# Layer 1 with keys and values ahead of the second queries, wider-spaced heads, and rotary scores as split-float products

**Profiler page.** How to read it: one execution, slowest core, us unless ns; L and a number is a source line. 1 busy time by engine, 2 the same in 40 slices (tenths; PEclk the granted TensorE clock), 3 DMA queues, 4 the chain that set the end, 5 groups by cost and what they waited for, 6 DMA issues and landing times. The chain is left out here.

```text
span 2613.0 us, 31951 instructions
## 1 busy us (share of the span) xinstructions
PE 2508.2 (96%) x12244; PEld 1949.3 (75%) x12244; DVE 1220.3 (47%) x2104; ACT 1043.3 (40%) x1734; POOL 208.4 (8%) x292
## 2 busy tenths in 40 slices
PE   6789999999999999999889999999999999999998
PEld 2456788877777666776777677987888888889886
DVE  1221244445554322352554555567566544444664
ACT  2122333334442222242344344544454544664543
POOL 0000001101110000000112100000010001111200
PEclk9899999999999999999999999999999999999999
DMA  9657633433332666557536445666575566657653
GB/s 337 221 196 253 229 96 108 121 103 105 89 89 89 227 224 218 185 177 244 171 119 188 136 152 171 190 222 186 149 225 176 185 208 207 196 179 233 192 190 131
DMA packets 229383, 464.79 MB, mean 178 GB/s; under 512 B 16618, under 2 KB 41512, under 8 KB 227952
## 3 DMA queue, kind: packets, MB, share of 16 engines
q1 hardware_dynamic: 209104, 394.94, 46.7%
q0 software_dynamic: 20128, 67.81, 8.3%
HBM read 431.92 MB, written 30.77 MB: 177 GB/s over the span
## 5 line engine op out<-in xcount | busy, mean ns | idle before, releaser
L1921 PE MATMUL pp<-w_hi,hT_hi 128*128 128x512 f32 (+3 forms) x2904 | 1182.6, 407 | 28.1 <-DVE w_lo L1360 25.7
L1923 PE MATMUL pp<-w_hi,hT_lo 128*128 128x512 f32 (+3 forms) x2904 | 1123.1, 387 | 0.0
L1922 PE MATMUL pp<-w_lo,hT_hi 128*128 128x512 f32 (+3 forms) x2904 | 1121.3, 386 | 0.0
L1360 DVE TENSOR_TENSOR w_lo<-raw,w_hi 128x1024 fp32r<-128x1024 f32 (+4 forms) x570 | 672.1, 1183 | 827.0 <-ACT w_hi L1077 825.6
L1077 ACT ACTIVATE w_hi<-raw 128x1024 fp32r<-128x1024 f32 (+4 forms) x570 | 579.6, 1023 | 468.8 <-PE pp L1923 248.1
L1921 PEld LDWEIGHTS pp<-w_hi,hT_hi 128*128 128x128 f32 x2904 | 552.1, 190 | 212.8 <-issue 86.5
L1923 PEld LDWEIGHTS pp<-w_hi,hT_lo 128*128 128x128 f32 x2904 | 550.7, 190 | 107.4
L1922 PEld LDWEIGHTS pp<-w_lo,hT_hi 128*128 128x128 f32 x2904 | 553.0, 190 | 95.8 <-issue 7.5
L1241 ACT ACTIVATE arena<-pY 128x512 f32<-128x512 f32 (+2 forms) x114 | 62.1, 545 | 151.2 <-PE pY L2078 117.3
L914 POOL DMA_DIRECT2D scratch_u<-ust x46 | 33.6, 730 | 996.2 <-ACT ust L1139 996.1
L2091 PEld LDWEIGHTS pO<-arena 128*128 128x128 f32 x640 | 86.4, 193 | 11.6 <-issue 3.9
(11 more groups left out here) (286 smaller groups left out, 1664.5 us busy)
## 6 DMA issues: line engine op xcount, KB each, us to landing
raw<-in_w_mod_dram SPq DMA_DIRECT2D x192, 512.0 KB, 4.9
raw<-in_w_in_dram SPq DMA_DIRECT2D x168, 512.0 KB, 4.2
raw<-in_e_w_in_dram SPq DMA_DIRECT2D x104, 512.0 KB, 3.9
raw<-in_w_o_dram SPq DMA_DIRECT2D x64, 512.0 KB, 4.6
raw<-in_o_w_in_dram SPq DMA_DIRECT2D x64, 512.0 KB, 4.5
raw<-in_w_out_dram SPq DMA_DIRECT2D x64, 512.0 KB, 4.1
raw<-in_w_in_dram SPq DMA_DIRECT2D x56, 440.0 KB, 4.0
scratch_u<-ust POOLq DMA_DIRECT2D x35, 512.0 KB, 4.4
```

Source lines behind the costliest of these rows:

```text
L1360: dve.tensor_tensor(w_lo[:, g.s % SPLIT, 0:n], raw[:, g.n % RAW, 0:n], w_hi[:, g.s % SPLIT, 0:n].bitcast(F32), ALU.subtract).then_inc(lo_d ...
L1921: pe.matmul(dst, hT_hi[:, kk, o:o + P], hi[:, k, :], start=a, stop=False)
L1922: pe.matmul(dst, hT_hi[:, kk, o:o + P], lo[:, k, :], start=False, stop=False)
L1923: ins = pe.matmul(dst, hT_lo[:, kk, o:o + P], hi[:, k, :], start=False, stop=z)
```

**Starting point.**

| | us |
|---|---|
| time, median of 3 (2606.41 to 2611.0) | 2609.66 |
| the profiled execution, its own time | 2614.76 |
| its span in the trace | 2613.0 |
| TensorE busy in it | 2508.2 (96%) |
| TensorE weight loads | 1949.3 (75%) |
| VectorE busy | 1220.3 (47%) |
| ScalarE busy | 1043.3 (40%) |
| GpSimd busy | 208.4 (8%) |

**Task.**

```python
h = rmsnorm(x, norm_g[1]) * (1.0 + scale) + shift       # hc the same, from the context
u, uc = h @ o_w_in, hc @ o_w_in                          # c's q, k, v; d's low ranks; the gate
# mixer c
q, k = rmsnorm(q, q_g), rmsnorm(k, k_g)
q, k = apply_rope(q, cs128), apply_rope(k, cs128)
y1 = softmax(q @ concat(ck, k).T * 128 ** -0.5) @ concat(cv, v)
# mixer d
q  = rmsnorm(cq,  q_a_g)  @ w_q_b      # 8 heads x (128 + 64)
kv = rmsnorm(ckv, kv_a_g) @ w_kv_b     # 8 heads x (128 + 128)
q_pe, kpe = apply_rope(q_pe, cs64), apply_rope(kpe, cs64)
y2 = softmax((q_nope @ k_nope.T + q_pe @ kpe.T) * 192 ** -0.5) @ v
y = concat(y1, y2) * silu(ug)
x = x + gate * (y @ w_o[1])            # gate = silu(c) @ w_mod[1] + b_mod[1], last third
```

**Modification.** Three things. The 32 gate quanta of layer 1 join the list of mod quanta that starts in y0_3, so ten of them run in out0_3, eight in c_q0 and fourteen in c_kv; and the chunks run c_q0, c_kv, c_q1, d_q. The turned context tokens of layer 1 are made during c_q0, not c_q1. From the ninth unit on, mixer c's units stand five slots apart, not four, and the rotary key is rotated and turned 13 and 17 slots after d_kv, which were 21 and 25. Last, mixer d's rotary scores: the 64 rotary columns of a query are turned twice into 128 rows, the upper 64 hold the rounded query and the lower 64 its rest; the key is turned into both halves, rounded, and its own rest is kept apart. The plain f32 product of 64 rows becomes one fp32r product of 128 rows and one of 64.

```diff
+        mod1 += whole([mod(f"gate1_{n}", 1, 8 + n, row=n) for n in range(4)])
         for n in range(4):
             ch = Chunk(f"out0_{n}", "res", "w_o0", 512 * n, 512, 4, ks=turned, layer=0)
             mod1 = self.run(ch, mod1, upto=5 if n == 3 else None)
+        self.tokens_first(ch, (5, 6, 7))
+
+        c_q0, c_q1 = (Chunk(f"c_q{n}", "u", "o_w_in", 512 * n, 512, 2, dst="u1", layer=1) for n in range(2))
+        mod1 = self.run(c_q0, mod1, 2)
+        mod1 = self.run(Chunk("c_kv", "u", "o_w_in", 1024, 512, 4, dst="u1", layer=1), mod1)
         assert not mod1
-        self.tokens_first(ch, (5, 6, 7))
-
-        gate1 = whole([mod(f"gate1_{n}", 1, 8 + n, row=n) for n in range(4)])
-        for n in range(2):
-            gate1 = self.run(Chunk(f"c_q{n}", "u", "o_w_in", 512 * n, 512, 2, dst="u1", layer=1), gate1, 2)
-        self.run(Chunk("c_kv", "u", "o_w_in", 1024, 512, 4, dst="u1", layer=1), gate1)
+        self.run(c_q1)
         self.run(Chunk("d_q", "lat", "o_w_in", 1536, 512, 2, layer=1))
...
         for p in range(8):
-            add(q1 + max(-1, p - 2), "x_turn", 1, 2 * p, 0)
-            add(C["c_q1"].q0 + 2 * p, "x_turn", 1, 2 * p, 2)
+            add(q1 + (-1, -1, 0, 1, 2, 3, 4, 6)[p], "x_turn", 1, 2 * p, 0)
+            add(C["c_q0"].q0 + (7, 9, 10, 13, 15, 16, 19, 21)[p], "x_turn", 1, 2 * p, 2)
...
-        self.attend("c", lambda n, u: first + 18 + 4 * (2 * n + u), {"load": 12, "ssq": 9, "rope": 6, "front": 3})
+        self.attend("c", lambda n, u: first + 18 + 4 * (2 * n + u) + max(0, 2 * n + u - 8), {"load": 12, "ssq": 9, "rope": 6, "front": 3})
         first = C["kv_b3"].q1
         add(C["d_kv"].q0, "tables", "d")
-        add(C["c_kv"].q1 + 69, "kpe_rope")
-        add(C["c_kv"].q1 + 73, "kpe_turn")
+        add(C["d_kv"].q1 + 13, "kpe_rope")
+        add(C["d_kv"].q1 + 17, "kpe_turn")
...
                 if m == "d":
-                    copy(QT[0:64, par, 256:512], b[0:64, 256:512], -M.scale)
+                    q_pe = qpe[:, par, :]
+                    copy(q_pe, b[:, 256:512], -M.scale).then_inc(pe_hi, 1)
+                    copy(QT[:, par, 0:256], b[:, 0:256], -M.scale)
+                    eng.wait_ge(pe_hi, n + 1)
+                    eng.scalar_tensor_tensor(q_pe[64:128], b[64:128, 256:512], -M.scale, q_pe[64:128].bitcast(F32), ALU.mult, ALU.subtract).then_inc(freed[name], 1)
+                    return
...
             def kpe_turn():
                 act.wait_ge(filled["Y"], left["Y", ("kpe_turn",)])
-                act.activation(kpeT[0:64, :], pY[0:64, :], ACT.Copy).then_inc(freed["Y"], 1)
+                act.activation(kpe_hi, pY[:, :].rearrange("p (k n) -> p k n", k=2), ACT.Copy).then_inc(kpe_hi_made, 1)
...
+                    rope_64(x[:, :, 0:64], t1, t2, tab_b[:, :, 0, 0:64], tab_b[:, :, 1, 0:64])
+                    ins = dve.tensor_tensor(x[:, :, 64:128], t1, t2, ALU.add)
...
+            def kpe_turn():
+                dve.wait_ge(kpe_hi_made, 1)
+                dve.tensor_tensor(kpe_lo, pY[0:64, :].rearrange("p (k n) -> p k n", k=2), kpe_hi[0:64].bitcast(F32), ALU.subtract).then_inc(freed["Y"], 1)
...
                 for t in range(4):
-                    ins = pe.transpose(b[0:64, 128 * t:128 * t + 128], KPE[:, t, :], ident)
+                    pe.transpose(b[0:64, 128 * t:128 * t + 128], KPE[:, t, :], ident)
+                    ins = pe.matmul(b[64:128, 128 * t:128 * t + 128], KPE[:, t, :], ident, start=True, stop=True)
...
                     for t in range(2):
-                        pe.transpose(b[0:64, 256 + 128 * t:384 + 128 * t], QR[:, h.qi % 2, 256 + 64 * t:320 + 64 * t], ident)
+                        pe.transpose(b[:, 256 + 128 * t:384 + 128 * t], QR[:, h.qi % 2, 256 + 128 * t:384 + 128 * t], ident)
...
                     if m == "d":
-                        ins = pe.matmul(b[:, 0:w], QT[0:64, h.qi % 2, 256 + 128 * x.qt:384 + 128 * x.qt], kpeT[0:64, x.k0:x.k1], start=False, stop=True)
+                        q_pe = qpe[:, h.qi % 2, 128 * x.qt:128 * x.qt + 128]
+                        pe.matmul(b[:, 0:w], q_pe, kpe_hi, start=False, stop=False)
+                        ins = pe.matmul(b[:, 0:w], q_pe[0:64], kpe_lo, start=False, stop=True)
```

More of the change, by code:

```diff
@@ L700, in build @@
         squares_made, a_scaled, lam_sums, lam_exps = sem("squares_made"), sem("a_scaled"), sem("lam_sums"), sem("lam_exps")
-        kpe_roped = sem("kpe_roped")
+        kpe_roped, kpe_hi_made, pe_hi = sem("kpe_roped"), sem("kpe_hi_made"), sem("pe_hi")
         i_here, i_roped, ik_roped, i_acc = sem("i_here"), sem("i_roped"), sem("ik_roped"), sem("i_acc")
@@ L721, in build @@
         b_mask = at(8192, 2, 512)
-        KR1, kpeT = at(8192, 512), at(8704, 512)
+        KR1 = at(8192, 512)
+        kpe_hi, kpe_lo, qpe = hT_hi[:, 14:16, 256:512], hT_lo[0:64, 14:16, 256:512], hT_hi[:, 12:14, 256:512]
         gsub, lamv = at(9216, 128), at(9344, 4, 64)
@@ L969, in load @@
                     pool.dma_start(q[:, 0:2, :], tokens(dram["uq"], 192 * n, 2)).then_inc(q_here[qs], 16)
-                    pool.dma_start(QR[:, qs, 256:384].rearrange("p (t n) -> p t n", n=64), tokens(dram["uq"], 192 * n + 128, 2, 64)).then_inc(q_here[qs], 16)
+                    pool.dma_start(QR[:, qs, 256:512].rearrange("p (t n) -> p t n", n=128)[:, :, 0:64], tokens(dram["uq"], 192 * n + 128, 2, 64)).then_inc(q_here[qs], 16)
                 else:
@@ L1625, in rope @@
                     t1, t2 = (a[:, 0:128].rearrange("p (t n) -> p t n", t=2) for a in (rt1, rt2))
-                    x = QR[:, h.qi % 2, 256:384].rearrange("p (t n) -> p t n", t=2)
-                    ins = rope_64(x, t1, t2, tab_b[:, :, 0, 0:64], tab_b[:, :, 1, 0:64])
+                    x = QR[:, h.qi % 2, 256:512].rearrange("p (t n) -> p t n", t=2)
+                    rope_64(x[:, :, 0:64], t1, t2, tab_b[:, :, 0, 0:64], tab_b[:, :, 1, 0:64])
+                    ins = dve.tensor_tensor(x[:, :, 64:128], t1, t2, ALU.add)
                 else:
@@ L1828, in _ @@
                     "ssq": ssq, "rope": rope, "max": max_, "probs": probs, "copy": copy, "finish": finish, "a_scale": a_scale,
-                    "kpe_rope": kpe_rope, "i_rope": i_rope, "ik_rope": ik_rope, "i_acc": i_acc_, "i_top": i_top,
+                    "kpe_rope": kpe_rope, "kpe_turn": kpe_turn, "i_rope": i_rope, "ik_rope": ik_rope, "i_acc": i_acc_, "i_top": i_top,
                     "g_log": g_log, "g_less": g_less_, "g_finish": g_finish, "fl_add": fl_add, "fl_min": fl_min_}
```

**Estimate beforehand.** TensorE was taken to set the time between 1150 and 1560 us, idling only in a few gaps. Sum: 2609.7 - 5.3 (stacked rotary scores, net) - 2 (mixer c's gaps) = 2602.4 us; predicted 2602.5 us, range 2595 to 2608.

**Outcome.** New time over old: 0.9975, so close to no change.

The changed kernel takes 2603.58 us (median of 7, 2599.47 to 2606.68), the kernel before 2610.14 us (median of 7, 2606.41 to 2611.0): ratio 0.9975, 95% interval 0.9964 to 0.9986. That is 6.6 us less, inside the range of the prediction and 1.1 us over its point.

The account below looks back on a forecast made before the run.

Parts of the forecast that it names:

- the rotary product saves 6.3 us in mixer d: Mixer d's rotary scores: two split-float matmuls, 0.46 us, replace a plain f32 product of 0.85 us, 16 times; saves 6.3 us.
- turning the key twice costs 1 us: Mixer d's rotary key: four more small products turn it, an estimated 1 us, leaving 5.3 us of the saving.
- the big gap stays: TensorE's gap of 6.0 us, of 8.3 in front of the turned keys, expected unchanged: same fourteen equal quanta after as before.
- the gaps of mixer c shrink by 2 us: Gaps behind small turns and value products, 3.6 and 3.2 us: one unit fewer in d_kv and five-quanta spacing save 2 us.
- The rival: Context tokens' columns, wanted about 16 quanta earlier, come late: 10 us new gaps, about 2614 us; slower by over 0.2%: 0.09.

**Why the prediction's time was right, and where its sum was not.**

Here "turned" means transposed on TensorE, a quantum is six matmuls of one token tile, and a gate quantum is a short one that works on a block of the gate weights. The main cause of the 6.6 us (2610.14 to 2603.58, ratio 0.9975, 0.9964 to 0.9986) is two savings of like size. The stacked rotary scores alone made the kernel 2605.18 us against 2609.38 (ratio 0.9985, 0.9976 to 0.9994); the new order, gates and spacing without them 2603.97 us (ratio 0.9981, 0.9972 to 0.9990). The first is TensorE work gone in a stretch where it is always busy; the second is in TensorE's gaps ahead of mixer c's turned keys: the first fell from 6.0 to 2.8 us, as gate quanta no longer stand behind the last group of the keys' chunk, and the one ahead of the second key head, 2.3 us, is gone. All its other waits between 1150 and 1560 us grew, from 11.0 to 12.9 us. By medians the two savings sum to 9.6 us; whether the 3 us to 6.6 is a true loss the intervals do not tell.

**That the rotary product saves 6.3 us in mixer d (16 x 0.39, which is 6.2): right.** In the traces one unit's scores and the matmul behind them went from 2.34 to 1.94 us, 16 x 0.40 = 6.4, and mixer d's stretch was 6.0 us shorter with the stacked scores than without in two pairs of runs (178.1 and 172.1 us, 179.4 and 173.4 us). The Trainium skill, FP8 and Floating Point Precision, "TensorE Precision Notes", says that a true fp32 product makes four passes through the array. The trace agrees: a plain f32 product took about 0.85 to 0.95 us for 512 columns where an fp32r one took 0.227.

**That turning the key twice costs 1 us: half of what it is.** With the clock full it took 2.70 us against 0.70, 2.0 us more. The estimate priced the four added products alone; but they alternate with the four turns, and turns that ran four in 0.39 us no longer run back to back: a pair takes 0.59 us. So the product's net is 6.4 - 2.0 = 4.4 us, and the run with it alone lost 4.2.

**That the big gap stays, since the same fourteen quanta of equal length stand ahead of the turned keys: wrong.** It went from 6.04 to 2.84 us. Before, two of the fourteen were gate quanta, 1.2 us for both where two long ones hold TensorE 2.7, so TensorE ran dry 1.5 us sooner after the keys' last evacuation (18.6 against 20.2 us). The other part is the way of the keys through DRAM: 15.1 us from their last store to their data before, 13.4 after, with the DMA engines at 1.02 to 1.06 of their time in both. The sum closes for these two executions: 1.5 + 1.7 = 3.2 us. The second term is the weaker one: where the program up to the gap was the same but for the rotary scores, the way took 13.4, 14.2 and 14.1 us, and the gap was 2.84, 3.64 and 3.55. The Trainium skill, DMA: Bandwidth & Descriptors, "Issuing engines are not separate DMA queues", says that transfers of every issuing engine interleave on the same 16 engines; the trace agrees, as the keys' store and load, issued by GpSimd, took 10.2 us where the share was 0.81 to 0.84 with the weights' and gates' stream, and 15.1 us where it was 1.04 to 1.06. Moving the gate quanta one group later, so that the last two stood behind the keys' chunk again, brought the gap to 5.37 us, with TensorE at half clock behind it, and a gap of 1.54 us ahead of the second key head came back. That second gap stands in the three traces with gate quanta behind the keys' chunk and in none of the five without; by which way they make it was not taken apart.

**That the gaps of mixer c shrink by 2 us, as its units are spread: wrong.** The waits in front of turned probabilities fell from 4.7 to 2.2 us and those in front of value products grew from 3.2 to 4.4, but new ones came elsewhere, 1.5 us in front of the products of d's keys and values the longest, so that all waits but those for turned keys went from 11.0 to 12.9 us. The five-slot spacing shows nothing: with four slots again the kernel took 2599.6 us (ratio 0.9962, 0.9950 to 0.9975), and from the keys' store to mixer d both spend 175.1 us. What the spacing has in place of the turns' waits is a gap of 3.70 us in front of a value product, with half clock behind it. In the changed kernel's timeline and windows:

```profile
1363.55 0.69 ACT L1146 ACTIVATE ust<-pp,stat 128x512 f32<-128x512 f32 x1 [3.58 <-issue]
...
1365.08 0.59 ACT L1248 ACTIVATE arena<-pY 128x512 f32<-128x512 f32 x1
...
1365.77 2.04 PE L2106 MATMUL pO<-arena 128*128 128x128 f32 x8 [3.70 <-issue]
```

```profile
1365.00:1370.00 5.00, 4.23 (x14) 3.78 (x15) 1.65 (x3) 1.83 (x4) 0.73 (x1) 0.50 0.47 104
```

ScalarE stands for 3.58 us in front of an evacuation into a staging buffer, and the copy that the value product needs is behind it in ScalarE's order. The buffer's store was issued at 1360.27 us, 3.3 us before ScalarE goes on; that the store is what it waits for is read from the program and that time, not tested.

**The rival, that the context tokens' columns come late behind their norm: did not happen.** Between 1120 and 1180 us TensorE waited 0.65 us in all, each time for split weights.

So the time came out right through misses against each other, which is luck. Not in the sum were 5.5 us less of gaps ahead of turned keys, and the clock: between 1180 and 1420 us the kernel before has three stretches below full clock, the changed one one. Too kind were 1 us for the key, and 2 us for the spacing where the other waits grew by 1.9. With what was measured the sum is 4.4 + 5.5 - 1.9 = 8.0 us without the clock, inside the 3.7 to 9.4 that the interval leaves.

**What the prediction did not see: the new chunk order costs, by the traces.** The order of before with only the gates begun earlier took 2600.65 us (ratio 0.9967, 0.9954 to 0.9979), and with the stacked scores too 2597.77 us (0.9940, 0.9927 to 0.9954), below the whole change's interval. From the keys' store to mixer d it needs 143.0 us, with the key's second copy 145.1, where the new order needs 153.3 with it, the second queries' chunk taken out, with five slots and with four alike. The times alone are less sure: with four slots in both orders they are 0.9962 (0.9950 to 0.9975) and 0.9940 (0.9927 to 0.9954), intervals that just meet. In the new order the keys' chunk takes 14 gate quanta up to its last group but one, so the keys are stored into a full DMA stream; in the old one the second queries' chunk takes eight of them first. No run has the new order without gate quanta beside the keys, so the order and their place are not told apart. Of the 8 us the gap explains 2.0, longer waits behind it 2.7 (those over 0.3 us up to mixer d are 10.2 against 7.5 us), and a longer stretch below full clock an estimated 1.7, from the granted clock by five us (0.91, 0.50 and 0.91 from 1360 us against 0.84 and 0.82 from 1330 us); the rest was not taken apart.

**What to carry to other kernels.**

Count slots in time, not in number: a lead of fourteen slots is shorter when two are short, and short quanta that each bring a whole weight transfer belong far from a store and load that something waits for. When a change bundles a move of small work with a new order, run the move alone: here it was worth at least as much as the bundle (0.9967 and 0.9975, intervals that overlap), and with the other part of the bundle clearly more (0.9940). Price a saved product by its pace at full clock where TensorE never waits, and price added small matmuls in the order in which they are issued.

**What the runs showed of the hardware.**

- Four f32 turns of 64 columns in a row took 0.39 us to the next matmul; the same four, each followed by a plain f32 product of the same shape, took 2.37 us to the next matmul, 0.59 a pair.
- The granted clock behind a gap of TensorE: 0.70 in the five us behind 6.04 us, 0.50 behind 5.37 and 3.70 us, 1.00 behind 2.84 us. These levels mix full clock (2.4 GHz) and half (1.2 GHz) in a window. The length of the gap does not decide alone: it was 1.00 behind 2.98 us with mixer c's units four slots apart in the new order, but 0.66 behind 2.67 us in the old order with the gates early, and 0.66 behind 1.87 us in the kernel before. That stretch with the gates early:

```profile
1334.38:1339.38 5.00, 5.00 (x20) 4.18 (x21) 1.22 (x1) 1.54 (x2) 0.00 (x0) 0.66 0.47 144
```

- The clock can fall with no wait of TensorE at all. From 990 to 1120 us, in layer 0's output, the profile shows no wait of TensorE, and yet in the changed kernel it ran at half clock from 1060.6 to 1063.6 us, behind four gate products whose stationary operand has two rows (1058.23 to 1060.1 us), each split matmul 0.43 us behind the last and not 0.23. With those units four slots apart, which is the same program up to there, the same products at 1060.22 us were followed by full clock (1.00 from 1062 to 1065 us). In the changed kernel:

```profile
1061.00:1064.00 3.00, 3.00 (x9) 2.35 (x8) 0.00 (x0) 1.06 (x1) 0.00 (x0) 0.55 0.04 15
```

- One and the same program stretch, up to 944 us, differed by 2.8 us between two profiled executions; from there to the keys' last store the changed kernel and the one with its units four slots apart, still the same program, took 282.4 and 279.2 us; and medians of the kernel before differed by 2.5 us between chips: savings of a few us are read from stretches.
